# The end of a decoder layer: expert join, weighted rows and transposes summed in one bank per feature chunk

## The edit

Each feature chunk k of the prompt gets one PSUM bank of 512 columns, in which TensorE sums three things: the join of the last block for that chunk (`own`), the combined rows of tiles 0 to 2, turned by a matmul with the identity (`turn`), and the fourth tile. That fourth tile and the samples aren't combined first: their two rows are multiplied with diagonal matrices of the weights, `wdiag` (`turn_weighted`), which turns, weights and adds them at once. The diagonals are made by four VectorE operations after the routing weights. VectorE then does one add of 512 columns per chunk, and the prompt is stored in four parts of two chunks each, after the samples. The reads of `y2` begin with the samples' tile, and three `yc` buffers replace two.

```diff
@@ -250,13 +250,12 @@
 
         spread_last = big[:, 5120:5120 + NT]
         count2 = big[:, 5120 + NT:5120 + 2 * NT]
-        join_bank = [[B[6], B[7]], [B[4], B[5]], [B[2], B[3]], [B[6], B[7]], [B[4], B[5]]]
-        NJ = 10
+        wdiag = uxr[:, 1536:2048].rearrange("p (t k n) -> p t k n", t=2, k=2)
         wtab = big[:, 5120 + 2 * NT:5120 + 2 * NT + MAXBLK]
         last_two = topf[:, 0:2]
         zeros = uxr[:, 0:512]
         yb = [[ring[:, (2 * i + j) * 1024:(2 * i + j + 1) * 1024] for j in range(2)] for i in range(TT)]
-        yc = [ring[:, (2 * TT + i) * 1024:(2 * TT + 1 + i) * 1024] for i in range(2)]
+        yc = [ring[:, (2 * TT + i) * 1024:(2 * TT + 1 + i) * 1024] for i in range(TT - 2)]
 
         def sp_pages(ap):
 
@@ -402,18 +401,18 @@
             sp.wait_ge(y_scat[0], 16 * n_pair + 16)
             sp.wait_ge(y_scat[1], 16 * n_pair)
             sp.sem_inc(s["settle"], 1)
-            for t in range(TT):
+            for t in (TT - 1, *range(TT - 1)):
                 r = min(128, NT - 128 * t)
                 for k in range(2):
                     a = 2 * (k * NT + 128 * t)
                     sp.dma_start(yb[t][k][0:r, :], y2[a:a + 2 * r, :].rearrange("(p h) n -> p (h n)", h=2))\
                         .then_inc(y_back[t], 16)
             yT = o["yT"].rearrange("(k p) t -> p k t", p=128)
-            for t in range(TT - 1):
-                sp.wait_ge(s["final"], NJ + KT * (t + 1))
-                sp.dma_start(yT[:, :, 128 * t:128 * t + 128], xP[:, :, 128 * t:128 * t + 128]).then_inc(s["stored"], 16)
-            sp.wait_ge(s["final"], NJ + KT * (TT - 1) + 2)
+            sp.wait_ge(s["final"], 2)
             sp.dma_start(yT[:, :, NP:NT], xS[:, :, :]).then_inc(s["stored"], 16)
+            for c in range(4):
+                sp.wait_ge(s["final"], 2 + 2 * (c + 1))
+                sp.dma_start(yT[:, 2 * c:2 * c + 2, 0:NP], xP[:, 2 * c:2 * c + 2, :]).then_inc(s["stored"], 16)
             for p in range(2):
                 sp.sem_inc(s["settle"], 1)
                 sp.wait_ge(gathered[p], 16 * n_pair + 16 * (2 - p))
@@ -838,13 +837,9 @@
                     act.wait_ge(s["x_turned"], 2 * i + p + 2)
                     act.activation(XT[1 - p], B[0][:, :], ACT.Copy).then_inc(s["xT_ready"], 1)
 
-            for t in range(TT):
-                r = min(128, NT - 128 * t)
+            for t in range(TT - 2):
                 act.wait_ge(y_back[t], 32)
-                if t >= 2:
-                    act.wait_ge(s["c_turned"], NJ + 2 * t - 2)
-                act.activation(yc[t % 2][0:r, :], yb[t][0][0:r, :], ACT.Copy, scale=wts[0:r, 0, t:t + 1])\
-                    .then_inc(s["weighted"], 1)
+                act.activation(yc[t], yb[t][0], ACT.Copy, scale=wts[:, 0, t:t + 1]).then_inc(s["weighted"], 1)
 
 
         @block.vector
@@ -1187,6 +1182,10 @@
                               blks[:, :, 0, :].rearrange("p (t k) b -> p t k b", k=2),
                               wts[:, :, :].rearrange("p k t -> p t k").unsqueeze(3).to_broadcast([128, TT, 2, MAXBLK]),
                               ALU.mult).then_inc(s["weights_listed"], 1)
+            for t in range(2):
+                for k in range(2):
+                    ins = dve.tensor_scalar(wdiag[:, t, k, :], C["ident"], wts[:, k, TT - 2 + t:TT - 1 + t], None, ALU.mult)
+            ins.then_inc(s["weights_spread"], 1)
             ada_add(4 + 6, B[6])
             ada_add(4 + 7, B[2])
             dve.wait_ge(s["weights_summed"], 1)
@@ -1210,11 +1209,9 @@
                 dve_expert(n_last, p)
 
             def combine(t):
-                r = min(128, NT - 128 * t)
                 dve.wait_ge(y_back[t], 32)
                 dve.wait_ge(s["weighted"], t + 1)
-                dve.scalar_tensor_tensor(yc[t % 2][0:r, :], yb[t][1][0:r, :], wts[0:r, 1, t:t + 1], yc[t % 2][0:r, :],
-                                         ALU.mult, ALU.add).then_inc(s["combined"], 1)
+                dve.scalar_tensor_tensor(yc[t], yb[t][1], wts[:, 1, t:t + 1], yc[t], ALU.mult, ALU.add).then_inc(s["combined"], 1)
             def join_sample(f, bank, need):
                 add = part[:, 0:4 * NS].rearrange("p (k b q) -> p k b q", k=4, b=NB)
                 if need is not None:
@@ -1225,32 +1222,16 @@
                 dve.tensor_tensor(xS[:, 4 * f:4 * f + 4, :], xS[:, 4 * f:4 * f + 4, :],
                                   part[:, 0:4 * NS].rearrange("p (k t) -> p k t", k=4), ALU.add).then_inc(s["final"], 1)
             dve.wait_ge(s["ada_done"], 14)
-            for c in range(4):
-                for h in range(2):
-                    k = 4 * h + c
-                    dve.wait_ge(s["c_turned"], 2 * c + h + 1)
-                    dve.scalar_tensor_tensor(xP[:, k, :], join_bank[c][h][:, :], modT[:, 5 * KT + k, 0:1], xP[:, k, :],
-                                             ALU.mult, ALU.add).then_inc(s["final"], 1)
+            combine(0)
+            dve.wait_ge(s["c_turned"], 1)
             for f in range(2):
-                dve.wait_ge(s["c_turned"], NJ - 1 + f)
-                join_sample(f, join_bank[4][f][:, 0:4 * NS].rearrange("p (k t) -> p k t", k=4), NJ - 1 if f else None)
-            dve.wait_ge(s["final"], NJ)
-            combine(0)
-            for t in range(TT):
-                if t < TT - 1:
-                    combine(t + 1)
-                for f in range(2):
-                    dve.wait_ge(s["c_turned"], NJ + 2 * t + f + 1)
-                    bank = B[2 * (t % 2) + f]
-                    if t < TT - 1:
-                        for k in range(4 * f, 4 * f + 4):
-                            x = xP[:, k, 128 * t:128 * t + 128]
-                            dve.scalar_tensor_tensor(x, bank[:, (k % 4) * 128:(k % 4) * 128 + 128], modT[:, 5 * KT + k, 0:1], x,
-                                                     ALU.mult, ALU.add).then_inc(s["final"], 1)
-                    else:
-
-                        join_sample(f, bank[:, :].rearrange("p (k t) -> p k t", k=4)[:, :, 0:NS],
-                                    NJ + KT * t + f if f else None)
+                join_sample(f, B[6 + f][:, 0:256].rearrange("p (k t) -> p k t", k=4), f or None)
+            for t in range(1, TT - 2):
+                combine(t)
+            for k in range(KT):
+                dve.wait_ge(s["c_turned"], 2 + k)
+                dve.scalar_tensor_tensor(xP[:, k, :], B[k][:, :], modT[:, 5 * KT + k, 0:1], xP[:, k, :],
+                                         ALU.mult, ALU.add).then_inc(s["final"], 1)
 
 
         @block.tensor
@@ -1689,33 +1670,45 @@
             for p in range(2):
                 pe_expert(n_last, p)
             pe.wait_ge(s["last_spread"], 3)
+            pe.wait_ge(s["weights_spread"], 1)
+            pe.wait_ge(s["xT_ready"], 2 * n_last + 3)
             pe.wait_ge(s["y_out"], 2 * n_last + 4)
-            for c in range(4):
-                if c == 3:
+
+            def own(k, cols, a, n):
+
+                h, c = divmod(k, 4)
+                pe.matmul(B[6 + h if n == NS else k][:, cols:cols + n], Yo[1][64 * h:64 * h + 64, 128 * c:128 * c + 128],
+                          spread_last[64 * h:64 * h + 64, a:a + n], start=True, stop=False)
+
+            def turn(t, k):
+                pe.matmul(B[k][:, 128 * t:128 * t + 128], yc[t][:, 128 * k:128 * k + 128], C["ident"], start=False, stop=False)
+
+            def turn_weighted(t, k, bank):
+                r = min(128, NT - 128 * t)
+                for i in range(2):
+                    last = pe.matmul(bank[:, 0:r], yb[t][i][:, 128 * k:128 * k + 128], wdiag[:, t - (TT - 2), i, 0:r],
+                                     start=False, stop=i == 1)
+                return last
+            pe.wait_ge(y_back[TT - 1], 32)
+            for k in range(KT):
+                own(k, NS * (k % 4), NP, NS)
+                last = turn_weighted(TT - 1, k, B[6 + k // 4][:, NS * (k % 4):NS * (k % 4) + NS])
+            last.then_inc(s["c_turned"], 1)
+            for k in range(KT - 2):
+                own(k, 0, 0, NP)
+            for t in range(TT - 2):
+                pe.wait_ge(s["combined"], t + 1)
+                if t == TT - 3:
                     pe.wait_ge(s["final"], 2)
-                for h in range(2):
-                    pe.matmul(join_bank[c][h][:, :], Yo[1][64 * h:64 * h + 64, 128 * c:128 * c + 128],
-                              spread_last[64 * h:64 * h + 64, 0:NP], start=True, stop=True).then_inc(s["c_turned"], 1)
-            pe.wait_ge(s["final"], 4)
-            for c in range(4):
-                for h in range(2):
-                    last = pe.matmul(join_bank[4][h][:, NS * c:NS * c + NS], Yo[1][64 * h:64 * h + 64, 128 * c:128 * c + 128],
-                                     spread_last[64 * h:64 * h + 64, NP:NT], start=True, stop=True)
-                    if c == 3:
-                        last.then_inc(s["c_turned"], 1)
-            for t in range(TT):
-                r = min(128, NT - 128 * t)
-                pe.wait_ge(s["combined"], t + 1)
```

(21 more changed lines are left out.)

## The computation

```python
h2 = _rmsnorm(x, g_ffn_norm) * (1 + sc2) + sh2
x = x + gt2 * _hier_moe(h2, w_group, b_group, w_expert, b_expert, w_gate, w_up, w_down)
...
# in _hier_moe, for each token: two experts and two weights
yr = lax.map(expert_block, (xr, blk_e)).reshape(n_blocks * ROW_BLOCK, D)
contrib = yr[dest].astype(jnp.float32) * w_s[:, None]
return jax.ops.segment_sum(contrib, tok_s, num_segments=N)
```

## Baseline

| | |
|---|---|
| time, median of 3 runs | 1059.01 us (1058.2 to 1061.22) |
| the profiled execution | 1059.95 us, span 1058.1 us |
| TensorE (PE) busy | 875.5 us, 83% |
| VectorE (DVE) busy | 252.0 us, 24% |
| ScalarE (ACT) busy | 256.2 us, 24% |
| DMA, mean | 384 GB/s |

### Profiler output for the unedited kernel

The page is one execution under the profiler, slowest core; times in us unless marked ns, Lnnn a source line. Parts: engine busy times, 40 slices in busy tenths (PEclk is TensorE's granted clock), DMA queues, the critical chain, the costliest instruction groups (busy, mean ns, idle before and its releaser), DMA issues. The chain is left out here.

```text
span 1058.1 us, 18707 instructions
## 1 busy us (share of the span) xinstructions
PE 875.5 (83%) x6996; PEld 449.2 (42%) x6996; DVE 252.0 (24%) x668; ACT 256.2 (24%) x671; POOL 118.5 (11%) x184
## 2 busy tenths in 40 slices
PE   4899989989969888999769987777777777777784
PEld 2333455336513463355444443443343444434343
DVE  0431210356025555333721000000000000000008
ACT  3311423137133463242301110110110110111111
POOL 0000130000000000004121211111111111111110
PEclk9899989989969999999859999999999999999996
DMA  9978999999899999979989999999999999999975
GB/s 371 419 261 313 395 401 389 401 387 358 306 396 385 323 394 387 378 251 409 416 312 424 425 425 426 428 427 426 425 428 427 425 428 427 424 428 425 426 287 187
DMA packets 109712, 406.60 MB, mean 384 GB/s; under 512 B 16491, under 2 KB 21228, under 8 KB 94802
## 3 DMA queue, kind: packets, MB, share of 16 engines
q1 hardware_dynamic: 102514, 393.65, 93.6%
q0 software_dynamic: 5344, 9.26, 2.3%
q10 hardware_dynamic: 1792, 2.88, 0.7%
HBM read 393.60 MB, written 20.20 MB: 391 GB/s over the span
## 5 line engine op out<-in xcount | busy, mean ns | idle before, releaser
L1662 PE MATMUL bank<-ring,big 128*64 128x256 f32 x2048 | 236.0, 384 | 72.7 <-DMA ring<-in_w_up 42.7
L1662 PEld LDWEIGHTS bank<-ring,big 128*64 128x64 f32 x2048 | 149.2, 138 | 171.8 <-DMA ring<-in_w_up 54.5
L1683 PE MATMUL bank<-ring,big 128*64 128x512 f32 x512 | 116.9, 598 | 15.2 <-ACT big L836 15.2
L834 ACT ACTIVATE big<-bank 128x256 f32<-128x256 f32 x32 | 12.3, 385 | 387.7 <-PE bank L1662 387.7
L1197 DVE TENSOR_TENSOR big<-big,bank 128x256 f32<-128x256 f32 x32 | 13.5, 422 | 303.3 <-ACT big L834 303.3
L1482 PE MATMUL bank<-hP,ring 128*128 128x512 f32 x160 | 71.3, 598 | 0.0
L1370 PE MATMUL bank<-ring,part 128*32 128x512 f32 x432 | 60.2, 644 | 12.4 <-DMA ring<-in_kT 12.4
L1683 PEld LDWEIGHTS bank<-ring,big 128*64 128x64 f32 x512 | 34.4, 136 | 77.2 <-issue 54.4
L484 POOL DMA_INDIRECT big<-h2d,topi x35 | 36.9, 1055 | 263.2 <-PE bank L1648 260.7
L1377 PE MATMUL bank<-ring,big 128*32 128x128 f32 x1728 | 57.0, 280 | 4.4 <-DMA ring<-in_v 4.4
L1201 DVE COPY big<-bank 128x512 f32<-128x512 f32 x32 | 22.1, 692 | 150.9 <-PE bank L1683 150.9
(11 more groups left out here) (322 smaller groups left out, 921.9 us busy)
## 6 DMA issues: line engine op xcount, KB each, us to landing
ring<-in_w_gate SPq DMA_DIRECT2D x32, 2048.0 KB, 27.4
ring<-in_w_up SPq DMA_DIRECT2D x32, 2048.0 KB, 27.5
ring<-in_w_down SPq DMA_DIRECT2D x32, 2048.0 KB, 27.2
ring<-in_kT SPq DMA_DIRECT2D x216, 256.0 KB, 8.5
ring<-in_v SPq DMA_DIRECT2D x216, 256.0 KB, 5.0
ring<-in_w_ada SPq DMA_DIRECT2D x12, 2048.0 KB, 13.9
wbuf<-in_kT SPq DMA_DIRECT2D x40, 256.0 KB, 8.4
wbuf<-in_v SPq DMA_DIRECT2D x40, 256.0 KB, 7.8
```

The lines of the kernel that those rows point to most:

```text
L1662: last = pe.matmul(B[1 + w][64 * f:64 * f + 64, 0:256], xv[:, c, h, :], wv[:, k, 256 * f:256 * f + 256], start=k == 0, stop=k == KT - 1)
L1683: last = pe.matmul(B[4 + p][64 * h:64 * h + 64, :], av[:, c, f, :], wv[:, k, 512 * h:512 * h + 512], start=k == 0, stop=k == FF // 128 - 1)
```

## On the chip

Run time went up by 0.81%.

The changed kernel takes 1067.88 us (median of 4 runs, 1066.98 to 1068.64) against 1058.61 before in the same comparison: ratio 1.0081, 95% interval 1.0064 to 1.0098. It is slower by 0.8%.

The account below looks back on a forecast made before the run. Weight loads bound the kernel up to the last expert, then one chain: from 1030.3, samples 5, joins 7.1, turns 5.1, weighted chunk 0.4 reach 1048; adds 1053.4, store 3.6, end 1057. Expected 1057.5 us, between 1054 and 1061.5.

Parts of the forecast that it names:

- The clock: TensorE's granted clock behind the last expert: taken as 1.00, since the new end has no gap without matmuls.
- The end: From TensorE's first matmul after the last expert's eviction, at 1030.3, to the span's end, forecast at 1057 us.
- The strongest way to the other side: At the end: clock falls to 0.50 all the same, or two-record matmuls' loads don't hide; "slower" had chance 0.15.
- The samples' 24 small matmuls: TensorE's sample part at the start of the end: 24 matmuls at 0.21 us each, 5 us.
- weight loads that don't hide: At the end, loads of two-record matmuls fail to overlap: alone adds some 5 us, 1063 us; "slower" overall 0.15.
- The prompt's joins: Eight 512-column join matmuls on TensorE at the end, each priced like a full-height one, 0.89 us, 7.1 together.
- The 24 turns: TensorE's turns of the prompt's combined rows, behind samples and joins: 5.1 us.
- Eight adds and the last store: After TensorE's 1048: eight VectorE adds of 0.67 us to 1053.4, then a 512 KB store of 3.6 us.
- The reads and combines in time for TensorE: Reads of y, done about 1039, and the combines are in by 1048, when TensorE's sum ends.
- the first weighted chunk: TensorE's first weighted chunk of the prompt, after the turns: 0.4 us, bringing its sum to 1048.

## Looking back

### Why the prediction was wrong

The prediction was about 1 us faster, and the kernel became 9 us slower. The main cause is TensorE's clock. The clock fell to half (granted 0.50) while TensorE was busy for all of the time, in the samples' matmuls of 64 columns, and stayed there for 13.7 us, until 1050; with those matmuls widened to 128 columns, and nothing else, the clock stayed at 1.00 in the profiled execution, the end was 5.5 us shorter, and the kernel took 1060.84 us instead of 1067.88. That is still 0.25% above the kernel before (interval 0.08 to 0.41%): a second, smaller part is TensorE's work itself, which I had priced too low.

Point by point. The end, from TensorE's first matmul after the last expert's eviction to the end of the span, took 35.1 us where 26.7 was forecast, and 26.3 us of it passed before the first feature chunk of the prompt was finished, where 17.7 was forecast:

- The clock. The forecast took the full clock for the whole end, since TensorE would have no pause in it ("The new end has no such gap, so I take 1.00"): this is the step that failed. I read from the kernel before that the clock falls when TensorE stands idle (1.00 while busy, 0.50 after 4 us without a matmul), and took busy records for a full clock. Busy isn't enough: 4.00 of 4.00 us busy, and 0.54. Cost: with the samples' matmuls widened, 20.8 us to the first finished chunk instead of 26.3. The wider matmuls themselves cost some 0.9 us (eight chunks at 1.06 instead of 0.95 us), so I estimate the clock's share at 6.4 us. The strongest way to the other side that I named did say "the clock falls to 0.50 all the same", but without a mechanism or a price, and I gave "slower" only 0.15. The Trainium skill, "TensorE: Matmul & The Clock Gate", section "Why this matters for your kernels", advises to keep TensorE busy without idle gaps; by that rule the clock would have held here, and the trace shows otherwise.
- The samples' 24 small matmuls at 0.21 us each, 5 us: 9.6 us measured. At the full clock a chunk of three took 0.95 us, 7.6 for the eight chunks, and 8.5 when widened to 128 columns. I priced them as if of one kind, but each chunk has a join of 64 rows and two weighted turns of 128 rows. With the joins also padded to 128 rows, same count and columns, the part took 5.6 us instead of 8.5: 15 changes between the two heights cost 2.9 us, 0.19 each. This term was mis-sized, and it is the second part of the loss. It is also the other half of the way I had named against myself, weight loads that don't hide: at a change the load and its matmul start together, without one the load starts 0.11 us ahead. The Trainium skill, "TensorEngine Tiling (Array Packing)", section "Key Properties", says that changing the tiling mode drains TensorE; the trace agrees, in that each change costs time and no weight load runs ahead across it.
- The prompt's joins at 0.89 us each, 7.1 for eight: 5.8 us at the full clock (3.7 for six and 1.05 for each late one). Six cost only four, because the two on the other half of the rows ran beside the others. A little too high, and when they alternated, six took 2.8 us.
- The 24 turns 5.1 us: 5.9 at the full clock, 0.24 for one.
- Eight adds and the last store, 5.4 + 3.6 = 9.0 us: 8.8. Right.
- The reads and combines in time for TensorE: right; TensorE has no pause between its first end matmul and the first finished chunk, and VectorE waits 12.35 us for it.

Sum with the samples widened, all at the full clock: 8.5 + 5.8 + 5.9 + 0.6 for the first weighted chunk = 20.8 us, where I had 17.7. With the changes of height gone as well, TensorE needed 17.9 us, and the kernel then took 1057.34 us (ratio 0.9988, interval 0.9976 to 1.0000). That this meets the forecast sum is in part luck: the samples (5.6 for 5.0), the turns (5.9 for 5.1) and the first weighted chunk (0.6 for 0.4) are above it and the joins (5.8 for 7.1) below.

What stays open is what made the clock fall in those matmuls. That it fell in them is shown twice: with them widened it held, and with the joins run ahead of them it held through the joins and fell in the samples again, 5 us after their start. But it also fell when the samples' weighted turns were left out, in the large joins of 64 rows behind eight small ones; one of the ten runs with the widened matmuls took 1066.76 us; and the clock came back at different points of the end in different kernels (1034, 1046, 1047, 1050). That the 64 rows of the joins played a part beside the 64 columns is possible; no run told the two apart.

### What to carry to other kernels

A TensorE that shows busy isn't at its full clock for that: read the granted clock by stretch, and where a change puts small matmuls in a row, give the half clock a price of its own, for them and for what runs behind them; here most of its cost fell on the joins and turns behind. Price a mixed sequence from a row with the same mix: here matmuls of 64 and of 128 rows in turn took 8.5 us, and 5.6 us when all had 128. And when work moves from several engines onto one to break a chain of waits, the one engine's sum is the new chain, so every term of it counts in full.

### What was not expected of the hardware

- More columns made TensorE faster: 24 matmuls of 128 columns took 8.5 us where 24 of 64 columns took 9.6, and the six joins behind them ran at the full clock, 3.7 us instead of 7.3.
- A 64-row f32 join of 512 columns adds almost nothing where one on the other half of the rows runs, even when the order doesn't alternate: six in the order four and two took 3.7 us, six alternating 2.8, while one full-height matmul of that size takes 0.89. Matmuls on the free half even started ahead of their turn: with the weighted turns left out, the first large join started at 1029.45, and the last three records of the small joins, which stand before it in the program, from 1029.55 on.
- Going from a 64-row to a 128-row matmul, or back, cost about 0.19 us each time (2.9 us for 15 changes).
